# Hybrid decoder block: paired gate/up matmuls for narrow expert slots, a looped down product, and padded value columns

## What was changed

- Six width classes instead of four: 192, 224, 256, 320, 384, 512 (`PE_WIDTHS`). `TILE_WIDTHS` stays.
- For a width of at most 256 the high weights meet both halves of x in one matmul of twice the width, that writes both halves of the bank; the low weights meet the high half of x as before. So there are two matmuls for each k in place of three. ScalarE takes out the bank's second half with the bias (`rest_out`), VectorE adds the first half to it (for gate, then the minimum in an instruction of its own).
- For wider slots the three matmuls stay, in another order of operands.
- `bias` holds the up bias plus one, and the clip limits are moved by one.
- The two column halves of the down product become a loop of two passes; transposes of the next slot are under a condition in it.
- `act_high` and `act_low` are placed later in the order of ScalarE and VectorE.
- In attention the value buffer has 64 zero columns behind each head's 64, and each matmul of `weigh` covers 128 columns, both heads of a pair being summed in one range of PSUM.

```diff
@@ -625,7 +625,7 @@
...
         kb = sb("k", [P, 2, PAIRS, 4, P], F32R)
-        vb = [sb(f"v{r}", [P, W]) for r in range(4)]
+        vb = [sb(f"v{r}", [P, H, 2 * DH]) for r in range(4)]
         mask_in_f32, identb, mask = sb("mask_f32", [P, 2 * P]), sb("identb", [P, P], BF16), sb("mask", [P, 2 * P], BF16)
...
@@ -665,7 +665,8 @@
...
                         sp.wait_ge(weighted, 2 * blk.n - 4)
-                    sp.dma_start(vb[blk.j][:], scratch["v"][blk.tokens, :]).then_inc(v_in[blk.j], 16)
+                    sp.dma_start(vb[blk.j][:, :, 0:DH], scratch["v"][blk.tokens, :].rearrange("p (h c) -> p h c", h=H)
+                                 ).then_inc(v_in[blk.j], 16)
             over_groups(sp, body)
...
@@ -729,12 +730,16 @@
...
                     pe.wait_ge(v_in[blk.j], 16 * round_of(blk) + 16)
-                for half in range(2):
-                    for pr in range(2):
-                        cols = slice(DH * head(u, half, pr), DH * head(u, half, pr) + DH)
+                for pr in range(2):
+                    h = head(u, 0, pr)
+                    cols = slice(DH * h, DH * h + 2 * DH)
+                    for half in range(2):
                         for c in range(blk.c0, 2):
+                            values = vb[(blk.j - 1 + c) % 4][:].rearrange("p h c -> p (h c)")
+                            c0 = 2 * DH * h + DH * half
                             ins = pe.matmul(psO[blk.j % 2][:, cols], probT[u][:, half, pr, c, :],
-                                            vb[(blk.j - 1 + c) % 4][:, cols], start=(c == blk.c0), stop=(c == 1))
+                                            values[:, c0:c0 + 2 * DH], start=(half == 0 and c == blk.c0),
+                                            stop=(half == 1 and c == 1))
                 ins.then_inc(weighted, 1)
...
@@ -745,7 +750,7 @@
...
                         weigh(*us[s - 2])
-            pe.wait_ge(mask_ready, 2)
+            pe.wait_ge(mask_ready, 2 + 4)
             us = units(over_groups(pe, body))
...
@@ -826,6 +831,8 @@
...
             v.tensor_copy(mask[:], mask_in_f32[:]).then_inc(mask_ready, 1)
+            for r in range(4):
+                v.memset(vb[r][:, :, DH:2 * DH], 0.0).then_inc(mask_ready, 1)
             before = over_groups(dve, body)
...
@@ -1126,7 +1133,7 @@
 
-PE_WIDTHS = (256, 320, 384, SLOT)
+PE_WIDTHS = (192, 224, 256, 320, 384, SLOT)
 TILE_WIDTHS = (256, 384, SLOT)
@@ -1450,7 +1457,7 @@
...
         x_hi = sem("x_hi")
-        bias_ready = sem("bias_ready")
+        bias_ready, rest_ready, gate_summed = sem("bias_ready"), sem("rest_ready"), sem("gate_summed")
         sig_ready, swish_ready = sem("sig_ready"), sem("swish_ready")
...
@@ -1471,6 +1478,14 @@
...
+
+        def paired(width):
+
+            return 2 * width <= SLOT
+
+        def halves(bank):
+
+            return bank[:].rearrange("p (a c) -> p a c", a=2)
 
...
@@ -1609,19 +1624,22 @@
...
                         pe.wait_ge(bank_free, USES * s + PAIR * pair + KD + i + 1 - BANKS)
-                        m = 0
                         for k in range(KD):
-                            for a, b in SPLIT3:
-                                ins = pe.matmul(ring[i][:, 0:width], wG[i][:, a, k, :], xT[:, b, k, 0:width],
-                                                start=(m == 0), stop=(m == 3 * KD - 1))
-                                m += 1
+                            hi, lo = (wG[i][:, a, k, :] for a in range(2))
+                            first, last = k == 0, k == KD - 1
+                            if paired(width):
+                                pe.matmul(halves(ring[i])[:, :, 0:width], hi, xT[:, :, k, 0:width], start=first, stop=False)
+                            else:
+                                for b in range(2):
+                                    pe.matmul(ring[i][:, 0:width], hi, xT[:, b, k, 0:width],
+                                              start=(first and b == 0), stop=False)
+                            ins = pe.matmul(ring[i][:, 0:width], lo, xT[:, 0, k, 0:width], start=False, stop=last)
                         ins.then_inc(bank_full, 1)
 
-            def down_tile(s, d, j):
-
-                dh, fp = divmod(d, DUNITS)
-                if d == DUNITS:
-                    pe.wait_ge(y_free, OPEN + 2 * ST * s + ST - j)
+            def down_tile(s, dh, fp, j):
+
+                if fp == 0:
+                    pe.wait_ge(y_free, 2 * ST * s + (ST - j) * dh + OPEN)
                 m = 0
...
@@ -1630,20 +1648,16 @@
...
 
-            def down(s, d, kind):
-                if d < DUNITS:
-                    pe.wait_ge(act_lo, OPEN + NF * s + FU * d + FU)
-                    pe.wait_ge(w_lo, base(s) + 13 + d)
-                else:
-                    pe.wait_ge(w_lo, base(s) + 18 + 2 * (d - DUNITS))
-                if d == 0:
-                    pe.wait_ge(y_free, OPEN + 2 * ST * s)
+            def down(s, dh, fp, kind):
+
+                pe.wait_ge(act_lo, OPEN + NF * s + FU * fp + FU)
+                pe.wait_ge(w_lo, STEP * s + (5 + fp) * dh + FIRST + 13 + fp)
                 with pe.If(kind > 2):
-                    down_tile(s, d, 3)
+                    down_tile(s, dh, fp, 3)
                 with pe.If(kind > 1):
-                    down_tile(s, d, 2)
-                down_tile(s, d, 1)
-                down_tile(s, d, 0).then_inc(down_done, 1)
+                    down_tile(s, dh, fp, 2)
+                down_tile(s, dh, fp, 1)
+                down_tile(s, dh, fp, 0).then_inc(down_done, 1)
 
...
@@ -1654,11 +1668,11 @@
...
                     after = table_entry(pe, keep, s + 1, TILE_CLASS, len(TILE_WIDTHS))
-                    for d in range(DUNITS):
-                        down(s, d, tiles)
-                        by_class(pe, after, TILE_WIDTHS, lambda width: turn(s + 1, width, use_of(s, GATED), d))
-                    for d in range(DUNITS, 2 * DUNITS):
-                        down(s, d, tiles)
+                    with pe.Fori(0, 2) as dh:
+                        for fp in range(DUNITS):
+                            down(s, dh, fp, tiles)
+                            with pe.If(dh < 1):
+                                by_class(pe, after, TILE_WIDTHS, lambda width: turn(s + 1, width, use_of(s, GATED), fp))
 
...
@@ -1693,6 +1707,22 @@
...
+
+            def rest_out(s, n, width):
+
+                pair, i = divmod(n, PAIR)
+                f = 2 * pair + i % 2
+                act.wait_ge(bank_full, use_of(s, n) + 1)
+                if n == 0:
+                    act.wait_ge(bias_ready, s + 2)
+                if i < 2:
+                    act.wait_ge(act_ready, OPEN + NF * s + (f - 3 if f > 3 else 0))
+                    out, column = gate[:, f % 4, 0:width], f
+                else:
+                    act.wait_ge(act_lo, OPEN + NF * s + (f - 1 if f > 1 else 0))
+                    out, column = up[f % 2][:, 0:width], NF + f
+                nc.scalar.activation(out, halves(ring[n % BANKS])[:, 1, 0:width], ACT.Identity,
+                                     bias=bias[:, column:column + 1]).then_inc(rest_ready, 1)
 
...
@@ -1717,17 +1747,18 @@
...
                     pair, i = divmod(n, PAIR)
-                    if i == 3:
-                        act_high(s, 2 * pair, width)
-                    elif i == 0 and pair:
-                        act_high(s, 2 * pair - 1, width)
+                    if paired(width):
+                        rest_out(s, n, width)
                     if n + 4 < GATED:
...
                         sigmoid(s, 2 * pair + i, n, width)
-                act_high(s, NF - 1, width)
+                    if i < 2 and pair:
+                        act_high(s, 2 * pair - 2 + i, width)
+                for f in range(NF - 2, NF):
+                    act_high(s, f, width)
 
...
@@ -1786,22 +1817,32 @@
...
                 dve.wait_ge(act_ready, OPEN + NF * s + (f - 3 if f > 3 else 0))
-                v.tensor_scalar(gate[:, f % 4, 0:width], ring[n % BANKS][:, 0:width], bias[:, f:f + 1], LIMIT,
-                                ALU.add, ALU.min).then_inc(bank_free, 1)
+                bank, out = ring[n % BANKS], gate[:, f % 4, 0:width]
+                if paired(width):
+                    dve.wait_ge(rest_ready, GATED * s + n + 1)
+                    v.tensor_tensor(out, bank[:, 0:width], out, ALU.add).then_inc(gate_summed, 1)
+                    dve.wait_ge(gate_summed, NF * s + f + 1)
+                    v.tensor_scalar(out, out, LIMIT, None, ALU.min).then_inc(bank_free, 1)
+                else:
+                    v.tensor_scalar(out, bank[:, 0:width], bias[:, f:f + 1], LIMIT, ALU.add, ALU.min).then_inc(bank_free, 1)
 
...
                 dve.wait_ge(act_lo, OPEN + NF * s + (f - 1 if f > 1 else 0))
-                v.tensor_scalar(up[f % 2][:, 0:width], ring[n % BANKS][:, 0:width], bias[:, NF + f:NF + f + 1], -LIMIT,
-                                ALU.add, ALU.max).then_inc(bank_free, 1)
+                bank, out = ring[n % BANKS], up[f % 2][:, 0:width]
```

(25 more changed lines are left out.)

## What the kernel has to compute

```python
# attention, for each of 3 dilations; 8 heads of 64, query blocks of 128, keys of this block and the one before
p = jnp.exp(sc - m); l = jnp.sum(p, axis=-1, keepdims=True)
o = jnp.einsum('bhrnqk,bhrnkd->bhrnqd', p, vw.astype(jnp.float32)) / l
...
# experts: 8192 token rows (2048 x 4), sorted by expert, 32 experts, D_FF = 1024
hgu = lax.ragged_dot(xs, w_gate_up, group_sizes) + b_gate_up[e_sorted]
gate = jnp.minimum(hgu[:, :D_FF], SWIGLU_LIMIT)
up = jnp.clip(hgu[:, D_FF:], -SWIGLU_LIMIT, SWIGLU_LIMIT)
act = (up + 1) * (gate * jax.nn.sigmoid(gate * SWIGLU_ALPHA))
y = lax.ragged_dot(act, w_down, group_sizes) + b_down[e_sorted]
```

## Where the time went without the edit

| what | value |
|---|---|
| time, median of 3 (range) | 4344.02 us (4329.7 to 4354.27) |
| profiled execution, its time | 4341.86 us |
| its span, mean granted TensorE clock | 4340.1 us, 0.939 |
| TensorE matmul, busy | 3992.7 us, 92% |
| VectorE, ScalarE, GpSimd, busy | 61%, 41%, 37% |
| gate/up matmuls (L1615), x12288 | 1734.2 us, 1449.3 to 4182.9 |
| down matmuls (L1628), x3888 | 945.1 us |
| value matmuls of attention (L736), x1200 | 174.3 us, 615.9 to 1042.2 |
| ScalarE weight copy (L1674), mean of one | 1048 ns |
| VectorE weight difference, gate/up (L1765) and down (L1771), mean of one | 1362 ns and 1399 ns |
| VectorE taking out a gate bank (L1789), an up bank (L1794), mean of one | 554 ns, 552 ns |

### Its profile

One profiled execution on the slowest core, in us unless ns is written; L12 is line 12 of the kernel. 1 busy time (PEld: TensorE's weight loads), 2 busy tenths in 40 slices (PEclk: granted clock), 3 DMA queues, 4 the chain that ended last, 5 costly groups with the idle time before them and its releaser, 6 DMA issues. The chain is left out here.

```text
span 4340.1 us, 75492 instructions
## 1 busy us (share of the span) xinstructions
PE 3992.7 (92%) x24028; PEld 3537.9 (82%) x24029; DVE 2637.1 (61%) x5025; ACT 1789.6 (41%) x3229; POOL 1613.3 (37%) x1163
## 2 busy tenths in 40 slices
PE   7997988996996699999999999999999999999975
PEld 6885877785775688989998899899899989899871
DVE  7776646544896555665574556666566545557644
ACT  3222335443331344544453444545445434445533
POOL 0000133553552333444443344444344434445333
PEclk9998989965996799999999999999999999999995
DMA  3112111113441456656563655666656535657644
GB/s 118 50 42 86 43 36 59 60 61 127 145 156 46 158 152 189 200 174 196 159 222 118 188 158 170 217 196 194 194 169 209 171 113 158 174 154 214 183 121 154
DMA packets 431722, 622.05 MB, mean 143 GB/s; under 512 B 20865, under 2 KB 287874, under 8 KB 431330
## 3 DMA queue, kind: packets, MB, share of 16 engines
q1 hardware_dynamic: 377538, 495.09, 35.1%
q0 software_dynamic: 37664, 85.26, 9.5%
q10 hardware_dynamic: 16128, 38.15, 2.2%
HBM read 529.40 MB, written 89.03 MB: 142 GB/s over the span
## 5 line engine op out<-in xcount | busy, mean ns | idle before, releaser
L1615 PE MATMUL ex_ps_ring<-ex_xT,ex_wg 128*128 128x256 f32 (+3 forms) x12288 | 1734.2, 303 | 8.0 <-issue 7.9
L1615 PEld LDWEIGHTS ex_ps_ring<-ex_xT,ex_wg 128*128 128x128 f32 x12288 | 1697.0, 189 | 46.3 <-issue 8.8
L1628 PE MATMUL ex_ps_y<-ex_wd,ex_actT 128*128 128x512 f32 x3888 | 945.1, 399 | 39.5 <-issue 20.4
L1628 PEld LDWEIGHTS ex_ps_y<-ex_wd,ex_actT 128*128 128x128 f32 x3888 | 721.0, 189 | 212.8 <-ACT ex_y L1715 26.8
L1765 DVE TENSOR_TENSOR ex_wg<-ex_raw,ex_wg 128x1024 fp32r<-128x1024 f32 x516 | 702.8, 1362 | 229.6 <-ACT ex_wg L1674 157.9
L1545 POOL DMA_INDIRECT hidden<-ex_y,ex_dest x162 | 255.4, 1577 | 929.3 <-ACT ex_y L1715 886.0
L1674 ACT CAST ex_wg<-ex_raw 128x1024 fp32r<-128x1024 f32 x384 | 402.6, 1048 | 359.1 <-PE ex_ps_ring L1615 308.6
L1568 POOL TENSOR_TENSOR ex_up<-ex_gate,ex_up 128x256 f32<-128x256 f32 (+2 forms) x256 | 327.9, 1281 | 379.7 <-DVE ex_up L1797 379.7
L1563 POOL TENSOR_TENSOR ex_gate<-ex_gate,ex_sig 128x256 f32<-128x256 f32 (+2 forms) x256 | 334.6, 1355 | 273.5 <-ACT ex_sig L1701 272.4
L1771 DVE TENSOR_TENSOR ex_wd<-ex_raw,ex_wd 128x1024 fp32r<-128x1024 f32 x256 | 358.1, 1399 | 15.2 <-ACT ex_wd L1689 14.6
L1789 DVE TENSOR_SCALAR ex_gate<-ex_ps_ring,ex_bias 128x256 f32<-128x256 f32 (+2 forms) x256 | 141.8, 554 | 337.7 <-PE ex_ps_ring L1615 337.6
(11 more groups left out here) (258 smaller groups left out, 4611.6 us busy)
## 6 DMA issues: line engine op xcount, KB each, us to landing
ex_raw<-in_w_gate_up SPq DMA_DIRECT2D x258, 1024.0 KB, 5.4
ex_raw<-in_w_down SPq DMA_DIRECT2D x128, 1024.0 KB, 5.1
branches<-at_o ACTq DMA_DIRECT2D x48, 264.0 KB, 2.1
mi_rows<-branches SPq DMA_DIRECT2D x16, 792.0 KB, 5.7
at_v<-values SPq DMA_DIRECT2D x48, 256.0 KB, 2.8
ga_x<-in_x SPq DMA_DIRECT2D x16, 512.0 KB, 3.3
ro_x<-in_x SPq DMA_DIRECT2D x16, 512.0 KB, 3.3
mi_x<-in_x SPq DMA_DIRECT2D x16, 512.0 KB, 3.5
```

Source lines behind the costliest of these rows:

```text
L1615: ins = pe.matmul(ring[i][:, 0:width], wG[i][:, a, k, :], xT[:, b, k, 0:width], start=(m == 0), stop=(m == 3 * KD - 1))
L1628: ins = pe.matmul(psY[j][:], actT[:, a, FU * fp + f, j * P:(j + 1) * P], wD[fp][:, b, f, :], start=(fp == 0 and m == 0), stop=(fp == DUNIT ...
```

## On the chip

Faster: a run takes 2.6% less time than it did.

| | time, us | ratio to before, 95% interval |
|---|---|---|
| before | 4337.55 (4329.7 to 4354.27) | |
| changed | 4225.69 (4223.87 to 4232.02) | 0.974 [0.9706, 0.9773] |

The account below looks back on a forecast made before the run. The prediction took TensorE to bound the kernel where the change acts, busy 492 of 500 us in the expert stage. Its terms summed as 4344 - 60 + 5 + 10 - 22 = about 4275 us, range 4195 to 4335.

Parts of the forecast that it names:

- The occupancy of the classes: Expert stage: the 17 narrow slots, about 200 rows each, were assumed as 8 at 192, 4 at 224, 5 at 256.
- A matmul of 192 or 224 columns costs almost as much as one of 256: Gate/up: narrowing alone brings little; two matmuls per k instead of three (360 ns) save 93 us over the narrow slots.
- VectorE takes part of it back: Narrow slots' gate/up: a bank costs VectorE 2.5 to 2.6 us against TensorE's 2.35 at 192; 60 of 93 us kept.
- The down loop's branches cost 5 us: Expert stage, down product: the branches of its new two-pass loop add some 5 us.
- Attention, 10 us more and 22 less: Attention: 128-column value matmuls add 10 us; full clock in the third dilation would give 45, counted at even odds as 22.
- The way to the other side: Experts: four-bank ring stalls, slower than three matmuls; attention: clock stays down, padded matmuls longer; 4375 us; over 0.5% slower: 0.07.

## Review

### Why the time came out as it did

The changed kernel took 4225.69 us against 4337.55; 4275 was forecast, with 4195 to 4335 as the range. The direction and the range held; the gain was forecast at 69 us and was 112. There are two main causes of the measured outcome, each shown by a run of its own. First, the 128-column value matmuls keep TensorE at full clock through attention: with that part alone the kernel took 4290.67 us against 4332.38, and with 64 columns put back in the changed kernel attention rose from 382.3 to 424.6 us, at a granted clock of 0.50 in its third dilation. Second, two matmuls in place of three, at narrower widths, shorten gate/up of 17 slots: 101 us gained, 37.5 given back in the down phase. This second cause rests on a part that the forecast took for a small cost: the loop around the down product, without which the same kernel took 4600.57 us.

**The occupancy of the classes: right.** Eight slots at 192, four at 224 and five at 256 were assumed from the row count; the trace has exactly these.

**A matmul of 192 or 224 columns costs almost as much as one of 256, and the two matmuls for each k cost 354, 320 and 293 ns at 256, 224 and 192: right.** Forecast gains in gate/up were 1, 5 and 8.5 us a slot at 256, 224 and 192; measured were 2.2, 6.2 and 8.2, together 101 us against 93. The forecast's support was thin, one routing matmul at half clock. With six classes but three matmuls, 192 columns took 0.112 us each in a dense run against 0.120 at 256: narrowing pays only because the pair carries twice the width.

**VectorE takes part of it back: right in size.** 33 of 93 us were forecast as lost, 37.5 of 101 were. The place was not as told: gate/up itself runs nearly at TensorE's pace (38.9 us for a 192 slot, of which TensorE is busy about 37.3), and VectorE carries its arrears into the down phase, where it had 20.52 us of work in place of 15.64 in one slot. TensorE there waits mostly for ScalarE's copy-out of `y` (36.5 us over all slots, 18.9 before), which comes late behind that work. With half of the weight differences left out the 192 slots' down phase fell from 29.0 to 25.6 us, and the kernel took 4188.36 us. In that run GpSimd's products, which had not changed, also got shorter (1621 to 1296 ns for one of them), so VectorE's load acts in part through GpSimd, and how much is open.

**The down loop's branches cost 5 us: wrong step.** They cost nothing that shows: the down phase of the 320 slots went from 36.84 to 36.40 us. And the loop's use was missed. With the loop written out, instruction queue q8 moved 5.18 MB in place of 0.56, TensorE waited 279 us with issue as the reason, and the kernel took 375 us more; some 85 us of that are the same matmuls taking longer, with the mean granted clock of the expert stage at 0.94 in place of 1.00. With six classes put into the kernel before, without pairs or loop, it took 4600.57 us as well. That code is fetched again is read from the queue; how much stays, and what decides it, no run here shows. The Trainium skill, "Runtime: NRT & Kernel Launch", section "Instruction fetch mechanics", says that code comes in blocks of 16 KiB; q8's packets agree, 5.18 MB in 316. Its remark that kernels prefer full unrolling where possible does not hold for this loop body: here the measurement decides.

**Attention, 10 us more and 22 less: the mis-sized term.** The padded matmuls were to cost 10 us; 16 of them went from 1.90 to 1.95 us, some 4 us in all. That full clock in the third dilation would give 45 us was counted at even odds, so as 22: the mechanism was named, but whether it would act was a coin. It acted, and with the attention part alone the kernel gained 42 us (26 to 52) where the two terms together had 12. Twelve score matmuls of the third dilation took 1.54 us at half clock and now 0.89. In the two profiled executions attention fell by more, 53.8 us; but the same attention code took 436.1 us in one execution and 419.1 in another, with a clock of 0.95 and 0.99 between 700 and 900 us, so the 12 us above 42 are put down to the execution. This term is 30 of the 43 us between the forecast gain and the measured one. The experts gave 68 us where 60 - 5 were forecast, 9 of the 13 us more being the loop and the wide slots, and the stretch between them took 5 back. The Trainium skill, "TensorE: Matmul & The Clock Gate", section "What's actually happening", says that the default state is throttled and that activity releases it. The trace agrees in so far as the clock was below 1.00 before attention's dense work (0.93 from 500 to 616 us in the changed kernel) and at 1.00 in it. But being busy was not enough to keep it: with 64 columns put back TensorE was at 0.50 in a window in which the profile has it busy 99.76 of 100 us, and with 128 columns it was at 1.00.

**The way to the other side** (the four-bank ring stalls under more VectorE and ScalarE work until it is slower than three matmuls, 4375 us) did not come: no narrow slot got slower. Code was the real risk, and stood nowhere in the forecast.

A part that was not forecast: the stretch between attention and experts grew by 5.3 us. It was 406.5 us in the other two kernels with four classes and 410.2 to 414.3 in the other four with six, which fits the added chained steps in the routing's table; it was not tried by itself.

### What to carry to other kernels

Before adding specialised copies of a loop body, look at the instruction queue and at idle time with issue as its reason: code that is fetched again as the loop runs can cost more than the specialisation gives (375 us here against 68), and a two-pass loop elsewhere in the body can pay for it. Where a narrow matmul costs as much as a wider one, padding the moving side costs almost nothing and may hold the clock; look at the granted clock, not at TensorE's busy share. Where the clock varies from one execution to the next, take the size of a gain from the medians of several, not from two traces. When the bounding engine gets faster in one phase, look for its helpers' arrears in the next.

### What the runs showed of the hardware that was not expected

- TensorE busy 99.75 to 100 of 100 us in the profile and yet at 1.2 GHz from 930 to 1030 us, in all three kernels with 64-column value matmuls; at 2.4 GHz to the end of attention in all five with 128 columns.
- Sixteen fp32 value matmul instructions: 1.90 us at 64 columns, 1.95 us at 128.
- The same matmuls and waits, written out in place of a loop of two passes: 316 packets of code in place of 34, and 4600.57 us in place of 4225.69.
- With the down product written out, matmuls right after a wait of 3.70 us for issue ran at half clock: 0.36 us where the same one took 0.25 some 4 us later.
- With VectorE's weight differences halved, GpSimd's unchanged products got shorter: 1621 to 1296 ns for the mean of one.
